# Hybrid attention regrouped by head pairs on TensorE, and its softmax one tile earlier on ScalarE and VectorE

**Profiler page.** How to read it: one execution, slowest core, us unless ns; L and a number is a source line. 1 busy time by engine, 2 the same in 40 slices (tenths; PEclk the granted TensorE clock), 3 DMA queues, 4 the chain that set the end, 5 groups by cost and what they waited for, 6 DMA issues and landing times.

```text
span 2957.7 us, 51029 instructions
## 1 busy us (share of the span) xinstructions
PE 2898.9 (98%) x19572; PEld 2557.5 (86%) x19572; DVE 1932.3 (65%) x3058; ACT 1314.8 (44%) x1952; POOL 0.2 (0%) x4
## 2 busy tenths in 40 slices
PE   9999999999999999999998999999999999999999
PEld 6888878887788878888888999999899999888998
DVE  5756763647747676334676667677676786787666
ACT  4332333423322332223335655555655565556555
POOL 0000000000000000000000000000000000000000
PEclk9999999999999999999999999999999999999999
DMA  8645642055546544332323665455456645554564
GB/s 251 196 121 176 188 128 82 30 157 159 164 139 179 171 145 144 106 89 88 112 86 101 194 181 168 141 160 164 142 151 192 189 131 166 159 162 136 164 193 135
DMA packets 614437, 439.36 MB, mean 149 GB/s; under 512 B 22172, under 2 KB 578040, under 8 KB 614136
## 3 DMA queue, kind: packets, MB, share of 16 engines
q1 hardware_dynamic: 613268, 436.70, 50.0%
q10 hardware_dynamic: 996, 0.23, 0.0%
HBM read 430.84 MB, written 1.05 MB: 146 GB/s over the span
## 4 chain that ended last, share of the span: by engine, by line
PE 87%; DVE 8%; ACT 2%; issue 1%; SPq 1%; DMA 1%; DVEq 0%; ACTq 0%
PE ps L476 27%; PE ps L478 26%; PE ps L477 26%; DVE wlo L425 2%; ACT whi L418 1%; PE ps L1834 1%; DMA raw<-ffn_w_in 1%; DVE normed L2724 1%; PE ps L1814 1%; SPq L745 1%; PE ps L891 1%; PE ps L1846 1%; DVE xl L2716 1%; PE ps L996 0%; PE ps L1300 0%
## 5 line engine op out<-in xcount | busy, mean ns | idle before, releaser
L476 PE MATMUL ps<-xh,whi 128*128 128x256 f32 (+1 forms) x3744 | 1205.4, 322 | 25.2 <-DVE wlo L425 5.7
L477 PE MATMUL ps<-xl,whi 128*128 128x256 f32 (+1 forms) x3744 | 1183.6, 316 | 0.0
L478 PE MATMUL ps<-xh,wlo 128*128 128x256 f32 (+1 forms) x3744 | 1183.5, 316 | 0.0
L425 DVE TENSOR_TENSOR wlo<-raw,whi 128x1024 fp32r<-128x1024 f32 x732 | 868.1, 1219 | 170.5 <-ACT whi L418 167.7
L418 ACT ACTIVATE whi<-raw 128x1024 fp32r<-128x1024 f32 x731 | 747.9, 1054 | 450.9 <-PE ps L478 380.0
L476 PEld LDWEIGHTS ps<-xh,whi 128*128 128x128 f32 x3744 | 705.4, 188 | 108.8 <-issue 45.3
L478 PEld LDWEIGHTS ps<-xh,wlo 128*128 128x128 f32 x3744 | 705.3, 188 | 50.8
L477 PEld LDWEIGHTS ps<-xl,whi 128*128 128x128 f32 x3744 | 706.1, 189 | 48.5
L476 PE MATMUL ps<-hid_h,whi 128*128 128x512 f32 (+1 forms) x1056 | 353.4, 335 | 0.0
L478 PE MATMUL ps<-hid_h,wlo 128*128 128x512 f32 (+1 forms) x1056 | 352.1, 333 | 0.0
L477 PE MATMUL ps<-hid_l,whi 128*128 128x512 f32 (+1 forms) x1056 | 351.9, 333 | 0.0
(11 more groups left out here) (387 smaller groups left out, 2609.6 us busy)
## 6 DMA issues: line engine op xcount, KB each, us to landing
raw<-ffn_w_in SPq DMA_DIRECT2D x176, 512.0 KB, 5.4
mod_pair<-ada_w SPq DMA_DIRECT2D x48, 1024.0 KB, 5.3
raw<-w_in SPq DMA_DIRECT2D x96, 512.0 KB, 4.6
raw<-w_ffn_in SPq DMA_DIRECT2D x88, 512.0 KB, 4.7
raw<-w_gate SPq DMA_DIRECT2D x64, 512.0 KB, 4.0
mod_w<-ada_w SPq DMA_DIRECT2D x24, 1024.0 KB, 10.6
raw<-ffn_w_out SPq DMA_DIRECT2D x64, 384.0 KB, 4.0
raw<-ffn_w_out SPq DMA_DIRECT2D x64, 320.0 KB, 3.7
```

What stands on the lines that cost most here:

```text
L425: nc.vector.tensor_tensor(split_at(unit, wlo, s, h), raw[:, s, h, :], split_at(unit, whi, s, h).bitcast(F32), ALU.subtract).then_inc(S("lo ...
L476: nc.tensor.matmul(dst, w_h, x_h, start=start, stop=False)
L477: nc.tensor.matmul(dst, w_h, x_l, start=False, stop=False)
L478: return nc.tensor.matmul(dst, w_l, x_h, start=False, stop=stop)
```

**Timings so far.**

| | before |
|---|---|
| median of three runs | 2959.8 us |
| the profiled execution | 2959.5 us |
| its span in the profile | 2957.7 us |
| TensorE matmul (PE), busy share of the span | 98% |
| TensorE weight load (PEld) | 86% |
| VectorE (DVE) | 65% |
| ScalarE (ACT) | 44% |
| granted TensorE clock, mean | 0.997 |
| chain that ended last: PE, DVE, ACT | 87%, 8%, 2% |
| attention matmuls L1814, L1834, L1846, busy | 27.6, 25.1, 26.3 us |

**Computes.**

```python
# per branch, per head h: q, k, v are [256, 64]
logits = q @ k.T * 64 ** -0.5              # fox: + cf[q] - cf[k]
logits = where(allowed, logits, -inf)      # causal, or causal and chosen keys
p = softmax(logits, axis=-1)
y[:, h] = p @ v
# then, over the four branches n:
proj[n] = y[n] @ w_branch[n]
merged = sum_n sigmoid(h @ w_gate[n] + b_gate[n]) * proj[n]
out = merged @ w_out
```

**Patch.** On TensorE the unit becomes a head pair. `scores(p)` issues both query halves together; `weighted(p)` multiplies the first key half with both query halves (256 columns) and the second key half with the second query half (128 columns), in four matmuls where six stood, once for each pair. The transposes lay their results in `a_pT` by key half and then head, so that the two query halves can be read as one operand. `weighted(p - 1)` and `scores(p + 1)` stand at the start of pair p, ahead of its two transposes. On ScalarE the first two exponentials come first, and the exponential of tile e + 2 follows the copy of tile e. On VectorE the normalisation of tile e + 1 follows the mask of tile e + 2. `LAST_HALVES` moves two half blocks, one each from places 11 and 15 to places 6 and 10.

```diff
@@ -629,7 +629,7 @@
                 return [j for j, p in enumerate(self.last) if lo <= p < hi]
 
         MAMBA_PLACES, ATTENTION_PLACES = 12, 18
-        LAST_HALVES = {0: 2, 2: 2, 3: 1, 5: 2, 7: 1, 9: 2, 11: 2, 13: 1, 15: 2, 17: 1}
+        LAST_HALVES = {0: 2, 2: 2, 3: 1, 5: 2, 6: 1, 7: 1, 9: 2, 10: 1, 11: 1, 13: 1, 15: 1, 17: 1}
         O_SLOTS = (0, 1, 2, 3, 5, 6, 7, 9, 10, 11, 12, 14, 16, 18)
         O_SPLITS = {(8, 0): 0, (8, 1): 2, (9, 0): 4, (9, 1): 5, (10, 0): 7, (10, 1): 8, (11, 0): 10, (11, 1): 10,
                     (12, 0): 12, (12, 1): 13, (13, 0): 22, (13, 1): 23}
@@ -1803,24 +1803,24 @@
                                              a_ik[hh, 0:(qt + 1) * P], start=True, stop=True)
                     m.then_inc(S("a_idx"), 1)
 
-                def scores(e):
-
-                    p, qt = divmod(e, 2)
-                    nk, bank = (qt + 1) * P, 4 + 2 * (e % 2)
-                    if e >= 2:
-                        pe.wait_ge(S("a_max"), 8 * a + e - 1)
-                    for j in range(2):
-                        hh = slice(64 * j, 64 * j + 64)
-                        m = nc.tensor.matmul(ps[:, bank + j, 0:nk], a_qk[hh, p, qt * P:(qt + 1) * P],
-                                             a_qk[hh, 4 + p, 0:nk], start=True, stop=which > 0)
-                    if which == 0:
-
+                def scores(p):
+
+                    for qt in range(NT):
+                        if p:
+                            pe.wait_ge(S("a_max"), 8 * a + 2 * p + qt - 1)
+                        for j in range(2):
+                            hh = slice(64 * j, 64 * j + 64)
+                            m = nc.tensor.matmul(ps[:, 4 + 2 * qt + j, 0:(qt + 1) * P], a_qk[hh, p, qt * P:(qt + 1) * P],
+                                                 a_qk[hh, 4 + p, 0:(qt + 1) * P], start=True, stop=which > 0)
+                        if which:
+                            m.then_inc(S("a_scores"), 1)
+                    for qt in range(NT if which == 0 else 0):
                         for j in range(2):
                             rows_, h = slice(64 * j, 64 * j + 16), 2 * p + j
-                            m = nc.tensor.matmul(ps[:, bank + j, 0:nk],
+                            m = nc.tensor.matmul(ps[:, 4 + 2 * qt + j, 0:(qt + 1) * P],
                                                  K("neg_sel")[rows_, 8 + h:9 + h].to_broadcast([16, P]),
-                                                 m_cs[rows_, 0:nk], start=False, stop=True)
-                    m.then_inc(S("a_scores"), 1)
+                                                 m_cs[rows_, 0:(qt + 1) * P], start=False, stop=True)
+                        m.then_inc(S("a_scores"), 1)
 
                 def turned(e):
 
@@ -1830,23 +1830,22 @@
                         pe.wait_ge(S("a_pT"), 8 * a + e)
                     for j in range(2):
                         for kt in range(qt + 1):
-                            at = (j * (qt + 1) + kt) * P
+                            at = (2 * kt + j) * P
                             m = nc.tensor.transpose(ps[:, 3, at:at + P], a_p[:, e % 4, j, kt * P:(kt + 1) * P], ident)
                     m.then_inc(S("a_t"), 1)
 
-                def weighted(e):
-
-                    p, qt = divmod(e, 2)
-                    pe.wait_ge(S("a_pT"), 8 * a + e + 1)
-                    if qt == 0 and p:
+                def weighted(p):
+
+                    pe.wait_ge(S("a_pT"), 8 * a + 2 * p + 2)
+                    if p:
                         pe.wait_ge(S("a_yl"), 4 * a + p)
-                    for kt in range(qt + 1):
+                    for kt in range(NT):
                         for j in range(2):
-                            at, h = (j * (qt + 1) + kt) * P, 2 * p + j
-                            m = nc.tensor.matmul(ps[64 * j:64 * j + 64, 2, qt * P:(qt + 1) * P],
-                                                 a_v[:, kt, h * 64:(h + 1) * 64], a_pT[:, e % 2, at:at + P],
-                                                 start=kt == 0, stop=kt == qt)
-                    m.then_inc(S("a_pv"), 1)
+                            at, h = (2 * kt + j) * P, 2 * p + j
+                            m = nc.tensor.matmul(ps[64 * j:64 * j + 64, 2, kt * P:T].rearrange("p (t n) -> p t n", n=P),
+                                                 a_v[:, kt, h * 64:(h + 1) * 64], a_pT[:, kt:NT, at:at + P],
+                                                 start=kt == 0, stop=kt == NT - 1)
+                    m.then_inc(S("a_pv"), 2)
 
                 beside_blocks(beside, 0)
                 pe.wait_ge(S("evac_done"), c.units + CREDIT)
@@ -1858,17 +1857,21 @@
                 if which:
                     pe.wait_ge(S("a_turned"), TURNS * layer + 2 + 4 * which)
                 scores(0)
-                scores(1)
-                for e in range(8):
-                    if e == 0:
+                for p in range(4):
+                    if p:
+                        weighted(p - 1)
+                    else:
                         beside_blocks(beside, 2)
-                    if e + 2 < 8:
-                        scores(e + 2)
-                    if e:
-                        beside_blocks(beside, 2 + 2 * e)
-                    turned(e)
-                    beside_blocks(beside, 3 + 2 * e)
-                    weighted(e)
+                    if p + 1 < 4:
+                        scores(p + 1)
+                    if p:
+                        beside_blocks(beside, 2 + 4 * p)
+                    turned(2 * p)
+                    beside_blocks(beside, 3 + 4 * p)
+                    beside_blocks(beside, 4 + 4 * p)
+                    turned(2 * p + 1)
+                    beside_blocks(beside, 5 + 4 * p)
+                weighted(3)
                 c.units += len(beside.units)
 
             def wout(layer):
@@ -2450,17 +2453,18 @@
                 place(0)
                 place(1)
                 exponentials(0)
+                exponentials(1)
                 for e in range(8):
                     place(2 + 2 * e)
                     if e and e % 2 == 0:
                         high(e // 2 - 1)
-                    if e + 1 < 8:
-                        exponentials(e + 1)
                     act.wait_ge(S("a_t"), 8 * a + e + 1)
                     if e >= 2:
                         act.wait_ge(S("a_pv"), 8 * a + e - 1)
                     n2 = 2 * (e % 2 + 1) * P
                     nc.scalar.activation(a_pT[:, e % 2, 0:n2], ps[:, 3, 0:n2], ACT.Copy).then_inc(S("a_pT"), 1)
+                    if e + 2 < 8:
+                        exponentials(e + 2)
                     place(3 + 2 * e)
                 beside_act(beside, layer, n, beside.splits(18, 24), [])
                 high(3)
@@ -3467,13 +3471,15 @@
                 masked(0)
                 masked(1)
                 place(1)
+                normal(0)
                 for e in range(8):
-                    normal(e)
                     if e and e % 2 == 0:
                         low(e // 2 - 1)
                     place(2 + 2 * e)
                     if e + 2 < 8:
                         masked(e + 2)
+                    if e + 1 < 8:
+                        normal(e + 1)
                     place(3 + 2 * e)
                     if which < 2:
                         choose_eight(which)
```

**Outcome.** New time over old: 1.0045, so close to no change.

The changed kernel took 2977.32 us (median of four runs, 2970.07 to 2982.36) against 2961.03 us for the kernel before in the runs beside them: a ratio of 1.0045, with an interval of 1.0031 to 1.0059 (the two medians alone give 1.0055). It is slower. The profiled execution is the fastest of the four (2970.07 us), with a span of 2968.3 us, 10.6 us longer than before.

A forecast was written before the change was run, and what follows sets the result against it. TensorE, busy for 98% of the span, was taken to bound the attention stages. Savings of 5 (pairs), 1 (forget-gate stages) and 0.7 us (waits), about 6.7 us, gave 2953.0 us, 8 chances in 10 between 2948.0 and 2958.5 us.

The forecast's parts named there:

- the sentence on the waits: TensorE's transposes waiting for VectorE's normalisation in the attention stages: about 4 of 4.7 us remain, 0.7 us gained.
- The wait that was to go: Even tile's normalisation wait: it goes, as normalisation now runs before VectorE blocks on the previous pair's output; no separate size.
- The strongest way to the other side: Mask and odd-tile normalisation waits, 1.45 us in half of 24 pairs: 17.4 replace 4.7 us, giving 2966.5 us; slower 0.09.
- The gain from grouping: Fewer TensorE matmul groups in attention: 5 us over 24 pairs plus 1 us in the forget-gate stages, 6 us saved.
- The value product alone: TensorE's value product in attention: one group of 0.81 us per pair replaces 0.96 us.
- The scores of a pair: TensorE's attention scores: forecast at 1.00 us a pair, with one group of 0.13 us gone.
- a deduction: Odd tile's transpose entering straight from projection blocks: perhaps 0.07 us off 0.28 us, leaving 0.21 us in each pair.

**Why the prediction was wrong.**

The prediction was 2953.0 us, and faster; the kernel took 2977.3 us and became slower, by the ratio 1.0045.

- **What failed** was the sentence on the waits: that VectorE's earlier normalisation takes one wait away and that about 4 of the 4.7 us would remain. Inside the six attention stages (three in each of two layers) TensorE waited 23.3 us instead: 13.5 us for low parts of the weights, where it had waited for none, and 9.8 us for the normalisation. The wait that was to go, an even tile's, did go; all five that are left stand at odd tiles and take up to 2.8 us. The prediction looked only at TensorE's wait for the normalisation and at VectorE's order, and never followed ScalarE's new order to the weight splits. The strongest way to the other side, given as 2966.5 us, named waits of the scores for both masks and of the odd tile's normalisation; the wait for the low part was not in it.
- **The main cause** is ScalarE's order. VectorE masks tile e + 2 in turn e of its loop. Before, ScalarE took its exponential a turn later, when the row maximum had long been there; it waited 6 times, 20.2 us. After, it takes it in the same turn, ahead of a weight split, and waits 44 times, 76.5 us. The split's high part comes late, VectorE's low part after it, and TensorE waits 22.6 us for low parts instead of 8.7. With ScalarE's order alone put back the kernel took 2950.9 us, 0.9947 of the kernel before; with that order alone put into the kernel before, 1.0129, there through waits for the normalisation (31.8 us) and not for low parts (9.3 us). Under pairs the order costs 1.0 to 1.3 per cent with either order of VectorE: 0.9947 against 1.0045 with its new one, 0.9996 against 1.0124 with its old one. In the six stages the changed kernel spent 25.2 us more than with ScalarE's order put back: 10.4 us of waits for low parts, 6.5 us of waits for the normalisation, and 7.6 us in which TensorE was busy longer with the same matmuls, 3.0 of them at a lowered clock. Moving only the exponential behind the split gave 0.9985, and the first two stages of each layer were then as short as with the order put back. So the position ahead of the split is the whole cost there, and in the third stages a part; the rest is read from the timeline as beginning at the second exponential, ahead of the first split, and no run moved that one alone.
- **What holds it together** is that VectorE and ScalarE run in order. The Trainium skill, "PSUM — Partial Sum Buffer", section "Engine vs sequencer instructions", says that their queues are strictly first in, first out. The traces agree: in a second stage ScalarE stood idle for 2.63 us in front of an exponential, and the weight split behind it began only after it.
- **The gain from grouping** was there, and the term was mis-sized: 6 us forecast, about 15 measured. With ScalarE's order put back, the six attention stages kept TensorE busy for 296.3 us against 311.4 before, both at a granted clock of 1.00. The value product alone was sized rightly (0.81 us forecast, 0.80 measured). The scores of a pair, forecast at 1.00 us, take 0.85. And in the first two stages of a layer a whole visit goes, that is, a stretch of attention matmuls between projection matmuls: value product and scores stood between projection matmuls twice for each pair, and stand there once.

A visit in a second stage, timeline of TensorE in the kernel before (start, us, engine, line, operation):

```profile
2626.50 0.28 PE L478 MATMUL ps<-whi,xl 128*128 128x256 f32 x1
2626.71 0.44 PE L1846 MATMUL ps<-a_pT,a_v 128*64 128x128 f32 x4
2627.08 0.70 PE L1814 MATMUL ps<-a_qk 64*128 64x256 f32 x4
2627.71 0.39 PE L476 MATMUL ps<-whi,xh 128*128 128x256 f32 x1
2627.94 0.28 PE L477 MATMUL ps<-wlo,xh 128*128 128x256 f32 x1
```

The same in the changed kernel with ScalarE's order put back:

```profile
2614.22 0.28 PE L478 MATMUL ps<-xh,wlo 128*128 128x256 f32 x1
2614.43 0.87 PE L1845 MATMUL ps<-a_pT,a_v 128*64 128x256 f32 x8
2615.23 0.93 PE L1813 MATMUL ps<-a_qk 64*128 64x128 f32 x8
2616.08 0.39 PE L476 MATMUL ps<-xh,whi 128*128 128x256 f32 x1
2616.30 0.28 PE L477 MATMUL ps<-xl,whi 128*128 128x256 f32 x1
```

From the first row to the last, less two projection steps of 0.12 us, a visit cost 1.44 - 0.24 = 1.20 us before, twice a pair, and costs 2.08 - 0.24 = 1.84 us once. That is 0.56 us a pair; the prediction had taken 0.28 and a deduction.

- **A visit's fixed cost** fits what the Trainium skill says in "TensorEngine Tiling (Array Packing)", section "Key Properties": changing the tiling mode drains TensorE. The rows show that a pair costs less when the shape of the matmuls changes three times instead of six; they don't show a drain by itself.
- **The pairs did not pay without VectorE's new order.** With the orders of ScalarE and VectorE both put back, and the half blocks still moved, the kernel took 0.9996 of the kernel before: TensorE waited 14.3 us for the normalisation, where it had waited 4.7. Of the combinations that were run, only VectorE's earlier normalisation with ScalarE's old order turns most of the saving into time (0.9947).
- **The two half blocks moved** in the third stages are a smaller part of the loss: with them alone put back, a third stage took 37.4 us, against 39.3 in the changed kernel and 33.7 before, and the kernel 1.0022 of the kernel before. TensorE's wait of 2.35 us for a low part in each third stage was then gone.
- **Open**: the four runs of the changed kernel spread over 12.3 us, and the trace is of the fastest. What the slower ones added is in no trace. VectorE's new order without pairs was not run, nor the half blocks put back together with ScalarE's order.

**What to carry to other kernels.**

When a step of a pipeline is moved ahead, count for each engine how far it then stands behind the step that feeds it. An exponential moved into the turn of its own mask has used up the slack it had, and whatever stands behind it in that engine's queue waits with it, here the weight splits that feed the busiest engine. Where work of different shape is put between long matmul runs, count the visits, since each one here cost over a microsecond and merging two gave back a quarter of their cost (0.56 of 2.40 us).

**What the runs showed of the hardware.**

Waits of the same length cost TensorE its clock in one place and not in another. The changed kernel's two third stages took 39.3 us each. In the second layer the granted clock was 0.91 on the mean, and TensorE was busy for 33.54 us with the matmuls that took 30.51 in the first layer at 1.00. Windows of two microseconds, three in the second layer and then one in the first (window, length, busy time of PE, PEld, DVE, ACT and POOL with their instructions, granted clock, share of the DMA engines, GB/s):

```profile
2692.00:2694.00 2.00, 0.60 (x6) 0.39 (x4) 1.93 (x5) 0.18 (x2) 0.00 (x0) 1.00 0.03 8
2694.00:2696.00 2.00, 1.30 (x11) 1.30 (x12) 0.65 (x1) 2.00 (x7) 0.00 (x0) 0.98 0.79 203
2696.00:2698.00 2.00, 2.00 (x12) 2.00 (x11) 1.54 (x2) 0.92 (x2) 0.00 (x0) 0.50 0.18 63
...
2110.00:2112.00 2.00, 2.00 (x18) 2.00 (x19) 0.27 (x1) 2.00 (x5) 0.00 (x0) 1.00 0.72 236
```

TensorE had waited 2.10 us for a normalisation in the first two, and ran at 0.50 (1.2 of 2.4 GHz) in the third. The wait at the same place in the first layer was 2.10 us as well, and 1.00 was granted after it (the last row). What made the difference is not shown. Both stages still took the same time, since later waits were shorter where the matmuls were slower: the last one for a normalisation was 1.26 us in the second layer and 2.77 us in the first.
